# In the openings of three matmul stages, the products of the last token quarter are taken high parts first

**Profile.** One profiled execution on the slowest core, in us unless ns is written; L12 is line 12 of the kernel. 1 busy time (PEld: TensorE's weight loads), 2 busy tenths in 40 slices (PEclk: granted clock), 3 DMA queues, 4 the chain that ended last, 5 costly groups with the idle time before them and its releaser, 6 DMA issues.

```text
span 2834.9 us, 41281 instructions
## 1 busy us (share of the span) xinstructions
PE 2790.0 (98%) x16438; PEld 2287.9 (81%) x16438; DVE 1780.9 (63%) x2820; ACT 1179.6 (42%) x1726; POOL 1414.0 (50%) x718
## 2 busy tenths in 40 slices
PE   9999999999999999999999999999999999999998
PEld 8877887888888878877778788888888788888886
DVE  8848685555568773256664576652555766648876
ACT  4334364444433344344453565542333533433331
POOL 4543358977768647610121111112223799847775
PEclk9999999999999999999999999999999999999999
DMA  6451302322255304501110111114440244453441
GB/s 225 94 156 52 108 16 101 112 104 97 100 186 186 105 23 149 202 31 45 60 53 32 54 47 57 56 53 164 160 152 26 75 155 161 159 212 121 154 152 71
DMA packets 116240, 302.40 MB, mean 107 GB/s; under 512 B 14672, under 2 KB 23296, under 8 KB 115776
## 3 DMA queue, kind: packets, MB, share of 16 engines
q1 hardware_dynamic: 116048, 299.76, 31.0%
HBM read 219.76 MB, written 79.95 MB: 106 GB/s over the span
## 4 chain that ended last, share of the span: by engine, by line
PE 85%; DVE 6%; issue 3%; POOL 2%; ACT 2%; DMA 1%; SPq 0%; DVEq 0%; ACTq 0%; POOLq 0%
PE PS L961 26%; PE PS L536 24%; PE PS L1141 4%; PE PS L1142 4%; PE PS L1140 4%; PE PS L585 3%; PE PS L587 3%; PE PS L586 3%; PE PS L1264 1%; PE PS L879 1%; POOL WL L3389 1%; PE PS L1294 1%; PE PS L1397 1%; DVE TL L2722 1%; PE PS L611 1%
## 5 line engine op out<-in xcount | busy, mean ns | idle before, releaser
L3389 POOL TENSOR_TENSOR WL<-WR,WH 128x1024 fp32r<-128x1024 f32 x241 | 599.2, 2491 | 1059.0 <-ACT WH L1537 1058.8
L1537 ACT ACTIVATE WH<-WR 128x1024 fp32r<-128x1024 f32 x242 | 253.9, 1054 | 312.0 <-POOL WR L3429 169.4
L961 PE MATMUL PS<-XH,WH 128*128 128x512 f32 x720 | 281.6, 391 | 8.7 <-DVE XL L2705 7.7
L961 PE MATMUL PS<-XH,WL 128*128 128x512 f32 x720 | 280.9, 390 | 0.0
L961 PE MATMUL PS<-XL,WH 128*128 128x512 f32 x720 | 280.8, 390 | 0.0
L536 PE MATMUL PS<-XH,WH 128*128 128x512 f32 x848 | 278.5, 409 | 1.0 <-DVE XL L2387 1.0
L536 PE MATMUL PS<-XL,WH 128*128 128x512 f32 x848 | 263.5, 392 | 0.0
L536 PE MATMUL PS<-XH,WL 128*128 128x512 f32 x848 | 262.0, 390 | 0.0
L2934 DVE TENSOR_TENSOR XF<-XF,PS 128x512 f32<-128x512 f32 x280 | 185.7, 681 | 69.9 <-PE PS L1142 69.6
L3389 POOL TENSOR_TENSOR WL<-DW,WH 128x1024 fp32r<-128x1024 f32 x70 | 178.5, 2557 | 101.1 <-ACT WH L1537 101.1
L1140 PE MATMUL PS<-WH,XH 128*128 128x512 f32 x560 | 217.8, 389 | 0.0
(11 more groups left out here) (423 smaller groups left out, 6096.1 us busy)
## 6 DMA issues: line engine op xcount, KB each, us to landing
WR<-in_weights SPq DMA_DIRECT2D x201, 512.0 KB, 3.4
HR<-hsum SPq DMA_DIRECT2D x70, 512.0 KB, 3.7
hsum<-CT SPq DMA_DIRECT2D x40, 512.0 KB, 3.1
DW<-in_weights SPq DMA_DIRECT2D x40, 512.0 KB, 6.4
hsum<-CT SPq DMA_DIRECT2D x40, 256.0 KB, 2.4
EI<-gates SPq DMA_DIRECT2D x20, 512.0 KB, 4.6
hbuf<-CT SPq DMA_DIRECT2D x14, 512.0 KB, 3.0
gates<-CT SPq DMA_DIRECT2D x12, 512.0 KB, 5.7
```

Of the source, the lines that this page charges most:

```text
L961: last = e.matmul(PS[:, u.b + at, :], a[:, k, :], b[:, k, :], start=start and k == 0 and a is w[0] and b is x[0], stop=stop and k == 3 and ...
L1537: e.activation(WH[:, v % NSPL, :], raw_at(r), ACT.Copy).then_inc(w_hi, 1)
L3389: e.tensor_tensor(WL[:, v % NSPL, :], raw_at(r), WH[:, v % NSPL, :].bitcast(F), ALU.subtract).then_inc(w_lo, 1)
```

**Old kernel.**

| what | value |
|---|---|
| median of 3 runs | 2836.88 us (2834.34 to 2837.02) |
| the profiled execution's own time | 2836.64 us |
| its span | 2834.9 us |
| TensorE busy | 2790.0 us, 98% of the span, 16438 matmuls, each with a weight load of its own |
| VectorE busy | 1780.9 us, 63% |
| GpSimd busy | 1414.0 us, 50% |
| ScalarE busy | 1179.6 us, 42% |
| TensorE's granted clock, mean | 0.998 of full speed |

**Computes.**

```python
x = layer_norm(ALPHA * x + mix, ln1_g, ln1_b)
ug = x @ w_up;  a, g = ug[..., :2816], ug[..., 2816:]
a = sum(conv_w[i] * a_pad[:, i:i + 1024] for i in range(3)) + conv_b
x = layer_norm(ALPHA * x + (silu(a) * g) @ w_down, ln2_g, ln2_b)   # end of block one
z = x @ w_in_2            # block two; its last 3 * 1024 columns are the gates
...
x = layer_norm_2(x + mix, ln1_w_2, ln1_b_2)
hmid = square(relu(x @ w_up_2));  x = layer_norm_2(x + hmid @ w_down_2, ...)
```

**Modification.** In each of the three openings, E3 and the late-upper product of the first plain tile are taken together. TensorE takes the eight matmuls of E3 that use high parts of x, then the eight of the plain tile that use high parts, each behind a wait for ScalarE's high part alone; then, behind the two waits for VectorE's low parts, the four matmuls of E3 with low parts and the four of the plain tile. The second plain tile's product and all that comes after it are as before. The number of matmuls and their operands are the same; the order in which a bank adds them up is another.

```diff
+        def pe_highs(e, o, w, x):
+            for k in range(4):
+                e.matmul(o, w[0][:, k, :], x[:, k, :], start=k == 0, stop=False)
+                e.matmul(o, w[1][:, k, :], x[:, k, :], start=False, stop=False)
+
+        def pe_lows(e, o, w, x, stop):
+            for k in range(4):
+                last = e.matmul(o, w[0][:, k, :], x[:, k, :], start=False, stop=stop and k == 3)
+            return last
...
+            def third_and_first(v, banks, vf, uf):
+
+                u = claim(e, (name, "E3", 1), at=banks["E"])
+                e.wait_ge(w_lo, v + 2)
+                e.wait_ge(x_hi, high_count(f, 6))
+                w, wf = cut_halves(v + 1)[1], cut_halves(vf)[0]
+                pe_highs(e, PS[:, u.b, :], w, XH[:, lower, late])
+                e.wait_ge(x_hi, high_count(f, 7))
+                pe_highs(e, PS[:, uf.b + 1, :], wf, upper_late[0])
+                e.wait_ge(x_lo, row_count(f, 3, 0))
+                pe_lows(e, PS[:, u.b, :], w, XL[:, lower, late], True).then_inc(u.full, 1)
+                e.wait_ge(x_lo, row_count(f, 3, 1))
+                pe_lows(e, PS[:, uf.b + 1, :], wf, upper_late[1], False)
...
             v1, banks = opened(1)
-            e.wait_ge(x_lo, row_count(f, 3, 0))
-            third(1, v1, banks)
-            e.wait_ge(x_lo, row_count(f, 3, 1))
-            for v, u in us:
-                last = pe_product(e, u, cut_halves(v)[0], upper_late, at=1, stop=False)
-            last.then_inc(x_u, 1)
+            third_and_first(v1, banks, *us[0])
+            v, u = us[1]
+            pe_product(e, u, cut_halves(v)[0], upper_late, at=1, stop=False).then_inc(x_u, 1)
```

**Outcome.** Change in run time: +0.18%.

The changed kernel takes 2841.77 us (median of 16 runs, 2839.86 to 2844.57) against 2836.68 of the kernel before beside it: 5.1 us more, a ratio of 1.0018 with a 95% interval of 1.0011 to 1.0024. It is slower, by a little less than 0.2%. The profiled execution took 2842.16, its span is 2840.4, 5.5 more than before. All lines behind the edit are 21 higher: L2705 is now L2726, L2709 L2730, L2722 L2743, L2801 L2822, L3389 L3410, L1755 L1776.

What follows compares the result with a forecast made beforehand. TensorE bounds the kernel nearly everywhere, but VectorE the openings of f1 and f2. Stage terms 1.8 + 2.8 - 0.7 = +3.9 us on the profiled 2836.64 give 2840.5, as a median 2840.8; range 2834.0 to 2844.5.

Steps and rivals of the forecast that it cites:

- the case within 0.2%: Whole kernel: the time stays within 5.7 us of no change, chance 0.68.
- The removed wait: At E3 in all three stages: some 0.5 us for weights replaces the low-part wait; E3 starts about 2.2 us earlier.
- L2801 does not stay: VectorE's sum before A7: earlier GpSimd cuts lengthen the four low parts; f1 and f2 +1.1 us each, g2 -0.7.
- the store of the late upper rows has ended by then: In g2, ScalarE's copies need not wait for this store, so they start the whole 2.5 us earlier.
- The longer stall: TensorE's idle time gathers before A7: 5.5 us in f1, 4.1 in f2, 3.2 in g2.
- The clock: Behind A7's wait it falls in f1 and f2, costing 1.7 us each, not in g2; g2's earlier 1.7 is saved.
- the step that 3.2 us would leave the clock up: In g2 before A7: a 3.2 us wait, nearer to 2.70 than 4.58, brings no fall of the clock.
- The sum: The three stages together: f1 +1.8, f2 +2.8, g2 -0.7, making +3.9 us.
- the 3.9 us "ahead" in g2: TensorE's lead in g2 before A7: 2.2 us from the earlier E3 and 1.7 from the saved clock.

Runs made afterwards that it cites:

- e1: The changed kernel with ScalarE's high copies of blocks 4 and 3 also waiting for the first plain tile: 2840.31 us against 2836.21, ratio 1.0013.
- e2: The changed kernel with GpSimd's second cut and sums waiting for VectorE's last low part in all three stages: 2835.16 us, ratio 0.9998.
- e4: The changed kernel with 20, 5 and 14 extra, overwritten matmuls (f1, g2, f2) in TensorE's stall before A7: 2838.84 us, ratio 1.0008.
- e5: The changed kernel with the new order in g2 alone, the old order in f1 and f2: 2836.06 us, ratio 0.9997.
- e7: The kernel before with nine extra matmuls in each of E3's three waits for the low part: 2835.06 us, ratio 0.9996.
- e3: The kernel before, old order on TensorE, with the same wait of GpSimd as e2: 2836.26 us, ratio 1.0001.
- e6: New order in g2 alone; in f1 and f2 the old order, e2's wait of GpSimd and nine extra matmuls in E3's wait: 2833.79 us, ratio 0.9989.
- e9: The kernel before with e7's matmuls, and GpSimd's second cut behind VectorE's last low part in f1 alone: 2833.47 us, ratio 0.9988.
- e8: The changed kernel with e2's wait in f1 and f2 alone, and eight extra matmuls before A7 in f1: 2832.59 us, ratio 0.9988.
- e10: The changed kernel with GpSimd's wait in f1 alone, and 8, 5 and 14 matmuls of e4's kind: 2834.05 us, ratio 0.9994.

**Why the prediction was right, and where not.**

The forecast was 2840.8 within 2834.0 to 2844.5, against 2841.77, and the case within 0.2% had the most of the chance. By its own steps:

**The removed wait** was right: E3 starts behind a wait of 0.3 to 0.5 us for its weights, and no wait for low parts follows.

**L2801 does not stay** was right in f1 and f2, in mechanism and size: 10.08 was forecast for the four from start to start, 10.02 measured, A7 1.1 later relative to TensorE's arrival at E3 (27.80 behind it against 26.73 in f1). e1 and e2 show that it is the turns: their rows are 9.0 long when the cuts ask as before, 6.8 with one cut between them.

**In g2 a size was off**: 10.08 was forecast, 8.97 measured, and A7 came 1.8 us earlier instead of 0.7. The step that failed was "the store of the late upper rows has ended by then", which was read from the DMA share of the kernel before. In the changed kernel ScalarE was released by the store, 1.57 us behind its own readiness, and the windows show the DMA engines busy up to 1071:

```profile
1070.00:1071.00 1.00, 1.00 (x7) 0.81 (x6) 1.00 (x2) 1.00 (x2) 0.00 (x0) 1.00 0.90 377
1071.00:1072.00 1.00, 1.00 (x6) 0.84 (x5) 1.00 (x1) 0.65 (x2) 0.28 (x1) 1.00 0.06 25
```

Counted from the last transposes the copies start at 1073.21 - 1053.87 = 19.34 instead of 1071.78 - 1051.47 = 20.31, 1.0 earlier and not 2.5, and the cut asks in the second of the four. The engines' idle share in a window is not the landing: it is 0.06 from 1071 on, and the release came at 1073.21. Why the store ended later was not looked into.

This size is not a fixed one either. ACT and DVE timelines of e4 and then e5, whose g2 is that of the changed kernel up to there:

```profile
1070.12 3.91 ACT L1778 ACTIVATE TH<-TR 128x1024 fp32r<-128x1024 f32 x4
...
1074.60 10.12 DVE L2745 TENSOR_TENSOR TL<-TR,TH 128x1024 fp32r<-128x1024 f32 x4
```
```profile
1071.60 3.91 ACT L1784 ACTIVATE TH<-TR 128x1024 fp32r<-128x1024 f32 x4 [2.34 <-DMA xup<-TH]
...
1073.64 6.81 DVE L2751 TENSOR_TENSOR TL<-TR,TH 128x1024 fp32r<-128x1024 f32 x4
```

Where the copies did not wait for the store, the four took what was forecast; where they waited 2.34 us, the four took 6.8, and TensorE waited 1.30 for pair 2's weights instead of for A7's second sum. g2 of e5 is 145.20 long, no shorter than with the old order in e7 (144.93). (e4 had a spell of half clock in g2, so its length can't be set beside these.)

**The longer stall** was right: 5.43 and 4.05 against 5.5 and 4.1. **The clock** fell where it was taken to fall, in f1 and f2, and not in g2, where the wait was 1.88 and not 3.2. So the step that 3.2 us would leave the clock up was not put to the test, and e1, where 3.01 us in f2 brought it down, speaks against it: that g2 came out without a fall is partly luck. The price of a fall was 1.7 in f2 as taken from the earlier trace rows, but 2.9 in f1, where it stayed low almost twice as long: f1 is +2.7 instead of +1.8. e4 confirms the part by itself.

**The sum** of the three stages was 3.9, and is 2.7 - 1.5 + 2.7 = 3.9 in the profiled executions; the two misses, of 0.9 up in f1 and 0.8 down in g2, cancel, and that is luck. The profiled executions then differ by 1.7 more through the chance spell at 1435. Between the medians the difference is 5.1, which is 1.3 more than the 3.8 of the profiles without that spell; what makes these 1.3 is not shown.

**What was missed** is how the kernel before behaves in its other executions. I took its profile, one fall in three waits, for typical. The mean granted clock was 0.9967 over 33 executions, 0.998 in the profiled one, and e7 raises it to 0.9978 by filling those waits. So most executions of before have falls behind E3. In f1 and f2 the chain covers them (e3 and e6 have the same f1 and f2 with and without, both with GpSimd ordered behind VectorE); in g2 nothing does in the profile of before (146.46 against the 144.9 of e7 and e9). The changed kernel has 0.9963 over 16, which is 1.1 us more of lost clock. The likely reading is that the change did not make many more falls: it moved those of f1 and f2 from a place where a later wait covers most of the cost to one behind A7 where less is covered. How often each fall comes was not measured apart from the profiles, so the 5.1 us of the medians can be split by stages only as these allow.

And the 3.9 us "ahead" in g2 were put together of 2.2 from the order and 1.7 from the clock: e7, with the old order and the same g2, shows that the order's part is worth nothing there either.

**What to carry to other kernels.**

Before taking a wait of the busiest engine away, follow the chain to its next wait: here it ran along VectorE, and in g2, where VectorE was in time, along GpSimd's cuts for pair 2, so TensorE's earlier start was worth nothing in any of the three stages. An earlier release has other customers: it brought GpSimd's cuts between VectorE's instructions, and each 1024-wide one made a VectorE instruction 2.2 us longer; the lever was to order GpSimd behind VectorE in f1 (in e8 in f2 too), which with waits of TensorE filled takes 2.4 to 3.5 us off the kernel before (e9, e8), with either order on TensorE. (e10, with the new order, is 1.8 under, which can't be told from none.) Where waits of several us can't be removed, it matters where they lie: idle time gathered in one place costs the clock as well.

**What the runs showed of the hardware.**

- VectorE and GpSimd took whole turns when both read two tensors from SBUF (the memory that holds x, the weights and their parts here): a low part of 128x1024 took 1.14 us from start to start alone, 2.2 with a 512-wide instruction of GpSimd in front of it and 3.35 with a 1024-wide cut (L2722 in f1 before, L2743 after). The forecast for four of them, 10.08, was within 0.06 us of what was measured in f1 (10.02).
- In the openings of all twelve profiles, waits of TensorE of 2.1 to 2.7 us were followed by half clock in 7 of 12 cases, with no plain tie to their length (2.15 was, 2.69 was not); those of 3.0 us and more (3.01, 4.05, 4.37, 5.43) in all four; those of 1.9 us ahead of g2's last transposes in 2 of 12 (e4, e8). The page "TensorE: Matmul & The Clock Gate" of the Trainium skill, section "HAM oscillation — how this bites in real kernels", says that a long enough wait throttles the clock again; the four longest agree, and shorter ones, down to 1.9 us, were followed by half clock too in some of these profiles.
- The clock can fall without a wait just ahead of it: behind eight matmuls of 48 rows, 3.7 us long, four of the twelve profiles had a spell of half clock.
